# A Mixture-of-Experts Stage on One Core: the 32 Overflow Slots of a Wide Expert Computed Tile by Tile with Its 64 Regular Slots

### Which function is being tuned?

```python
D_MODEL, SEQ, N_EXPERTS, TOP_K, D_EXPERT = 1024, 256, 32, 4, 1024

def moe_ffn(x, w_router, b_router, w1, b1, w2, b2):
    xt = x.reshape(-1, d)
    logits = (xt @ w_router + b_router).astype(F32)
    top_val, top_idx = lax.top_k(logits, TOP_K)
    top_w = jax.nn.softmax(top_val, axis=-1)
    comb = jnp.einsum("nk,nke->ne", top_w, jax.nn.one_hot(top_idx, N_EXPERTS, dtype=F32))
    for e in range(N_EXPERTS):
        hidden = xt @ w1[e] + b1[e]                      # w1[e]: 1024 x 2048
        gate = jnp.minimum(hidden[:, :D_EXPERT], 7.0)
        lin = jnp.clip(hidden[:, D_EXPERT:], -7.0, 7.0)
        act = gate * jax.nn.sigmoid(1.702 * gate) * (lin + 1.0)
        out = out + comb[:, e:e + 1] * (act @ w2[e] + b2[e])   # w2[e]: 1024 x 1024
```

### What does the change do?

A wide expert (count above 64) now has a block of its own in front of the loop that holds the whole expert. Its first 32 overflow slots are computed along with the 64 regular ones: their gather and transposed weights come first, then each w1 tile serves both sets of slots before `w1_used` is counted, and the second layer of the 32 slots lies between the halves of the regular one. A regular expert is the old code, with a branch to the common end behind it. Passes above 96 stay as they were. VectorE and ScalarE get the matching steps.

```diff
# TensorE
+            def choose_wide(e):
+                pe.wait_ge(sm["z_chosen"], 1)
+                for t in range(ST):
+                    tr(kb_[:, 256 + t * P:256 + (t + 1) * P], pwx[:, t, :])
+                for k in range(DC):
+                    for t in range(ST):
+                        ins = mm(kb_[:, 32 * k:32 * k + 32], lhsT=h[:, t, k * P:(k + 1) * P], rhs=pgx[:, t, 0:32], start=t == 0, stop=t == ST - 1)
+                ins.then_inc(sm["z_gathered"], 1)
+
+            def first_layer_wide(e, tokens):
...
+                for j in range(W1C):
+                    s = (NT + j) % W1C
+                    pe.wait_ge(tile_in[s], 16 * (tile_total[s] + e + 1))
+                    for k in range(2):
+                        for o, c in base:
+                            mm(o, lhsT=tokens(2 * j + k), rhs=w1s[:, s, 2048 * k + c:2048 * k + c + 512], ...)
+                    if j == 0:
+                        pe.wait_ge(sm["z_in"], 1)
+                    for k in range(2):
+                        for o, c in more:
+                            ins = mm(o, lhsT=xTx[:, 32 * (2 * j + k):32 * (2 * j + k) + 32], rhs=w1s[:, s, 2048 * k + c:2048 * k + c + 256], ...)
+                    yield ins
...
-            def expert(e):
+            def expert(e, wide):
...
+                if wide:
+                    pe.wait_ge(sm["xt_ready"], min(2 * p + 2 + par, NE))
+                    choose_wide(e)
+                for ins in first_layer_wide(e, tokens) if wide else first_layer(e, tokens, SLOTS):
                     ins.then_inc(sm["w1_used"], 1)
...
+                if wide:
+                    pe.wait_ge(sm["actT_ready"], 2 * e + 1)
+                    pe.wait_ge(sm["z_act"], 1)
+                    for j in range(2):
+                        ins = tr(ka[:, 256 + j * P:256 + (j + 1) * P], gmz[:, j * P:(j + 1) * P])
+                    ins.then_inc(sm["z_turned"], 1)
                 for n in second_layer(e, SLOTS, (0, 1, 4, 5, 2, 3, 6, 7)):
                     if n == 0 or n == 4:
+                        if n and wide:
+                            pe.wait_ge(sm["z_actT"], 1)
+                            second_layer_wide(e)
                         pe.wait_ge(sm["actT_ready"], 2 * e + n // 4 + 1)
                 n.then_inc(sm["y_filled"], 1)
+                if wide:
+                    pe.wait_ge(sm["z_ys"], 1)
+                    for t in range(ST):
+                        for k in range(2):
+                            mm(acc[t][k][:, :], lhsT=ptwx[0:32, t, :], rhs=ysx[0:32, 512 * k:512 * k + 512], ...)
...
             for e in range(NE):
                 nc.switch_bb(f"pe_wide{e}", parent=entry)
                 cnt = count_of(pe, e)
-                overflow(e, 32)
                 with pe.If(cnt > 96):
                     overflow(e, 32)
...
-                pe.br(f"pe_expert{e}")
+                expert(e, True)
+                pe.br(f"pe_done{e}")
             nc.switch_bb("pe_experts", parent=entry)
             for e in range(NE):
-                pe.br_cond(count_of(pe, e) > 64, on_true=f"pe_wide{e}", on_false=f"pe_expert{e}")
-                nc.switch_bb(f"pe_expert{e}", parent=entry)
-                expert(e)
+                pe.br_cond(count_of(pe, e) > 64, on_true=f"pe_wide{e}", on_false=f"pe_narrow{e}")
+                nc.switch_bb(f"pe_narrow{e}", parent=entry)
+                expert(e, False)
+                pe.br(f"pe_done{e}")
+                nc.switch_bb(f"pe_done{e}", parent=entry)
```

The same two loops change on VectorE and ScalarE. VectorE's part of a wide expert:

```diff
+                if wide:
+                    V.tensor_scalar(gmz, kd[:, 0:256], 7.0, None, ALU.min).then_inc(sm["z_clamped"], 1)
                 for k in range(2):
...
                     V.scalar_tensor_tensor(act_tok[:, c], ln_[:, c], 1.0, gm[:, c], ALU.add, ALU.mult).then_inc(sm["act_ready"], 1)
+                if wide:
+                    V.tensor_scalar(lnz, kd[:, 256:512], 7.0, -7.0, ALU.min, ALU.max)
+                    V.tensor_tensor(gmz, gmz, sgz, ALU.mult).then_inc(sm["z_swish"], 1)
+                    V.scalar_tensor_tensor(gmz, lnz, 1.0, gmz, ALU.add, ALU.mult).then_inc(sm["z_act"], 1)
```

More of the change, by code:

```diff
@@ L253, in build @@
         wr = arena[:, 10, 512:768].rearrange("p (k e) -> p k e", k=DC)
+        gmz, sgz, lnz = arena[:, 12, 768:1024], arena[:, 12, 512:768], arena[:, 10, 512:768]
+        actTz = arena[:, 10, 768:1024].rearrange("p (f c) -> p f c", f=8)
         comb = arena[:, 6, 0:64].rearrange("p (t e) -> p t e", t=2)
@@ L319, in build @@
                  "sig_ready swish_ready act_ready turned actT_ready y_filled ys_ready all_scattered "
-                 "x_pg x_gathered x_xt x_hidden x_clamped x_sig x_swish x_act x_turned x_actT x_weights x_ptw x_y x_ys").split()
+                 "x_pg x_gathered x_xt x_hidden x_clamped x_sig x_swish x_act x_turned x_actT x_weights x_ptw x_y x_ys "
+                 "z_chosen z_gathered z_in z_clamped z_sig z_swish z_act z_turned z_actT z_y z_ys").split()
         sm = {n: sem(n) for n in names}
@@ L762, in overflow @@
                 ins.then_inc(sm["x_ys"], 1)
-            def expert(e):
+            def expert(e, wide):
                 p, par = e // 2, e % 2
+                if wide:
+                    act.wait_ge(sm["z_gathered"], 1)
+                    act.sem_clear(sm["z_gathered"])
+                    A(xTx[:, 0:256], kb_[:, 0:256], ACT.Copy)
+                    A(ptwx[0:32], kb_[0:32, 256:512].rearrange("p (t c) -> p t c", t=2), ACT.Copy).then_inc(sm["z_in"], 1)
                 for k in range(2):
@@ L768, in expert @@
                     A(sg[:, 256 * k:256 * k + 256], gm[:, 256 * k:256 * k + 256], ACT.Sigmoid, scale=1.702).then_inc(sm["sig_ready"], 1)
+                if wide:
+                    act.wait_ge(sm["z_clamped"], 1)
+                    act.sem_clear(sm["z_clamped"])
+                    A(sgz, gmz, ACT.Sigmoid, scale=1.702).then_inc(sm["z_sig"], 1)
                 for k in range(2):
@@ L776, in expert @@
                     tokens_in(p + 1, par)
+                if wide:
+                    act.wait_ge(sm["z_turned"], 1)
+                    act.sem_clear(sm["z_turned"])
+                    A(actTz.rearrange("p (g j) c -> p j g c", g=4), ka[:, 256:512].rearrange("p (j g c) -> p j g c", j=2, g=4),
+                      ACT.Copy).then_inc(sm["z_actT"], 1)
+                    act.wait_ge(sm["z_y"], 1)
+                    act.sem_clear(sm["z_y"])
+                    for g in range(4):
+                        ins = A(ysx[0:32, 256 * g:256 * g + 256], kb_[32 * g:32 * g + 32, 0:256], ACT.Copy)
+                    ins.then_inc(sm["z_ys"], 1)
                 act.wait_ge(sm["y_filled"], e + 1)
@@ L786, in _ @@
                 cnt = count_of(act, e)
-                overflow(32)
                 with act.If(cnt > 96):
@@ L793, in _ @@
                     act.nop()
-                act.br(f"act_expert{e}")
+                expert(e, True)
+                act.br(f"act_done{e}")
             nc.switch_bb("act_experts", parent=entry)
             for e in range(NE):
-                act.br_cond(count_of(act, e) > 64, on_true=f"act_wide{e}", on_false=f"act_expert{e}")
-                nc.switch_bb(f"act_expert{e}", parent=entry)
-                expert(e)
+                act.br_cond(count_of(act, e) > 64, on_true=f"act_wide{e}", on_false=f"act_narrow{e}")
+                nc.switch_bb(f"act_narrow{e}", parent=entry)
+                expert(e, False)
+                act.br(f"act_done{e}")
+                nc.switch_bb(f"act_done{e}", parent=entry)
             for t in range(ST):
@@ L1141, in overflow, with expert @@
                 V.tensor_copy(ptwx[0:width], kc[0:width, 0:256].rearrange("p (t c) -> p t c", t=2)).then_inc(sm["x_ptw"], 1)
-            def expert(e):
+            def expert(e, wide):
                 p, par = e // 2, e % 2
+                if wide:
+                    for t in range(ST):
+                        V.tensor_scalar(pwx[:, t, :], io1[:, 64:192], rk[:, 0, t, e:e + 1], comb[:, t, e:e + 1], ALU.is_equal, ALU.mult)
+                        ins = V.tensor_scalar(pgx[:, t, 0:32], io1[:, 64:96], rk[:, 0, t, e:e + 1], None, ALU.is_equal)
+                    ins.then_inc(sm["z_chosen"], 1)
                 if par == 0:
@@ L1161, in expert @@
                     V.scalar_tensor_tensor(act_tok[:, c], ln_[:, c], 1.0, gm[:, c], ALU.add, ALU.mult).then_inc(sm["act_ready"], 1)
+                if wide:
+                    V.tensor_scalar(lnz, kd[:, 256:512], 7.0, -7.0, ALU.min, ALU.max)
+                    dve.wait_ge(sm["z_sig"], 1)
+                    dve.sem_clear(sm["z_sig"])
+                    V.tensor_tensor(gmz, gmz, sgz, ALU.mult).then_inc(sm["z_swish"], 1)
+                    dve.wait_ge(sm["z_swish"], 1)
+                    dve.sem_clear(sm["z_swish"])
+                    V.scalar_tensor_tensor(gmz, lnz, 1.0, gmz, ALU.add, ALU.mult).then_inc(sm["z_act"], 1)
             choose(0)
@@ L1167, in _ @@
                 cnt = count_of(dve, e)
-                overflow(e, 32, 64)
```

(76 more changed lines are left out.)

### What does the profiler show before the change?

The page is one execution under the profiler, slowest core; times in us unless marked ns, Lnnn a source line. Parts: engine busy times, 40 slices in busy tenths (PEclk is TensorE's granted clock), DMA queues, the critical chain, the costliest instruction groups (busy, mean ns, idle before and its releaser), DMA issues.

```text
span 1509.9 us, 17600 instructions
## 1 busy us (share of the span) xinstructions
PE 1357.1 (90%) x7448; PEld 706.6 (47%) x7448; DVE 407.8 (27%) x856; ACT 274.8 (18%) x483; POOL 114.3 (8%) x31
## 2 busy tenths in 40 slices
PE   5985898999989999889988899987889998999985
PEld 5975897876543333333334333334434334334321
DVE  4599788334411111011011111110101011101103
ACT  4343235530111111011101110110001101011101
POOL 2062564200000000000000000000000000000000
PEclk9997998999989999999998999997889998999998
DMA  8563222267659999999999499995819999599991
GB/s 285 104 168 98 92 86 83 67 213 264 229 215 374 415 418 419 417 415 419 417 417 413 182 395 416 418 416 210 324 59 398 417 415 394 212 395 417 417 419 61
DMA packets 112600, 452.65 MB, mean 300 GB/s; under 512 B 14376, under 2 KB 42280, under 8 KB 79176
## 3 DMA queue, kind: packets, MB, share of 16 engines
q1 hardware_dynamic: 112488, 451.16, 76.4%
HBM read 448.52 MB, written 2.62 MB: 299 GB/s over the span
## 4 chain that ended last, share of the span: by engine, by line
PE 58%; DMA 25%; DVE 10%; ACT 2%; issue 2%; POOL 1%; another core or an unknown queue 1%; SPq 0%; DVEq 0%; ACTq 0%
DMA w1s<-w_dram 24%; PE bank L1508 22%; PE bank L1520 9%; PE bank L1501 3%; PE bank L1424 3%; PE bank L1485 2%; PE bank L1230 2%; PE bank L1231 2%; PE bank L1232 2%; PE bank L1530 2%; PE bank L1432 2%; DVE w2s L932 2%; PE bank L1196 1%; PE bank L1559 1%; PE bank L1325 1%
## 5 line engine op out<-in xcount | busy, mean ns | idle before, releaser
L1508 PE MATMUL bank<-w1s,arena 128*64 128x512 f32 (+1 forms) x2560 | 491.2, 567 | 34.6 <-DMA w1s<-w_dram 34.5
L1508 PEld LDWEIGHTS bank<-w1s,arena 128*64 128x64 f32 (+1 forms) x2560 | 163.8, 137 | 360.9 <-issue 284.7
L1154 DVE TENSOR_SCALAR arena<-bank 128x256 f32<-128x256 f32 x64 | 24.2, 420 | 780.1 <-PE bank L1508 780.1
L1230 PE MATMUL bank<-hT_hi,w_hi 128*128 128x256 f32 x416 | 121.5, 292 | 5.2 <-DVE hT_lo L854 2.9
L1520 PE MATMUL bank<-gh,arena 128*64 128x512 f32 (+1 forms) x704 | 124.4, 537 | 1.7 <-ACT arena L756 1.7
L768 ACT ACTIVATE arena<-arena 128x256 f32<-128x256 f32 x64 | 23.9, 417 | 548.6 <-DVE arena L1154 548.6
L1231 PE MATMUL bank<-hT_lo,w_hi 128*128 128x256 f32 x416 | 118.7, 285 | 0.0
L1232 PE MATMUL bank<-hT_hi,w_lo 128*128 128x256 f32 x416 | 118.6, 285 | 0.0
L1520 PE MATMUL bank<-w2s,arena 128*64 128x512 f32 (+1 forms) x576 | 117.2, 572 | 0.6 <-ACT arena L756 0.6
L331 POOL TENSOR_TENSOR w_lo<-raw_w,w_hi 128x2048 fp32r<-128x2048 f32 x21 | 100.3, 4779 | 169.3 <-ACT w_hi L497 169.3
L932 DVE SCALAR_TENSOR_TENSOR w2s<-lngb,chp,w2s 128x256 f32<-128x256 f32 x120 | 87.7, 801 | 1.9 <-DVE arena L983 1.2
(11 more groups left out here) (245 smaller groups left out, 1059.8 us busy)
## 6 DMA issues: line engine op xcount, KB each, us to landing
w1s<-w_dram SPq DMA_DIRECT2D x128, 2048.0 KB, 22.5
w2s<-w_dram SPq DMA_DIRECT2D x32, 2048.0 KB, 19.9
gh<-w_dram SPq DMA_DIRECT2D x32, 2048.0 KB, 19.2
raw_w<-w_in_dram SPq DMA_DIRECT2D x24, 1024.0 KB, 5.2
w1s<-wo_dram SPq DMA_DIRECT2D x2, 2048.0 KB, 15.2
lngb<-lnp_dram SPq DMA_DIRECT2D x3, 1024.0 KB, 6.4
raw_w<-w_in_dram SPq DMA_DIRECT2D x8, 256.0 KB, 4.5
w1s<-wb_dram SPq DMA_DIRECT2D x1, 2048.0 KB, 7.9
```

The source lines that it names most:

```text
L1230: mm(o, lhsT=hi[:, k, j], rhs=hT_hi[:, k, :], start=k == 0, stop=False)
L1508: ins = mm(o, lhsT=tokens(2 * j + k), rhs=w1s[:, s, 2048 * k + c:2048 * k + c + cols], start=False, stop=j == W1C - 1 and k == 1, skip_gro ...
```

### What were the times without the change?

| what | value |
|---|---|
| time, median of 3 runs | 1509.98 us (1504.95 to 1513.37) |
| the profiled execution: own time / span | 1511.84 us / 1509.9 us |
| TensorE matmul busy | 1357.1 us (90%) |
| VectorE / ScalarE / GpSimd busy | 407.8 / 274.8 / 114.3 us |
| HBM read | 448.52 MB, mean 299 GB/s over the span |
| chain that ended last | PE 58%, DMA 25%, DVE 10%, ACT 2%, issue 2% |
| one w1 tile (2 MB), issue to landing | 22.5 us median, x128 |
| w1 layer matmuls, 64 slots (L1508) | 128*64 128x512, 414.9 us busy |
| w1 layer matmuls, 32 slots (L1508) | 128*32 128x256, x512, 35.2 us busy |

### What was predicted before the run?

Weights were to bound regular experts and TensorE the wide ones; 9.0 us saved less added costs left a net 6.5 us for each wide expert, four times that 26 us, giving 1484 us, range 1466 to 1502.

### Faster or slower?

The edit saved 0.77% of the run time.

The changed kernel takes 1498.47 us (median of 20 runs, 1486.64 to 1503.95) where the kernel before takes 1509.13 us (20 runs). The ratio is 0.9923, with a 95% interval of 0.9904 to 0.9941: faster by 0.8%, or 10.7 us, where 26 us were forecast. The profiled execution has a span of 1493.0 us, where it was 1509.9 us.

What follows compares the result with a forecast made beforehand.

Steps and rivals of the forecast that it cites:

- the weights set the pace in regular experts: Regular experts without a wide one near: 417 GB/s, about 30.1 us for one expert's weights, TensorE alone 27.1 us.
- TensorE does so at and behind a wide expert: At a wide expert TensorE holds all four w1 buffers; the five experts behind it have some 23 us of idle DMA.
- what TensorE saves there counts in full: The loop's end waits for weights, so DMA idle time anywhere before it was to count in full.
- the waits of the serial pass: Extra pass, to go: activations 3.5 less 0.7 us, copies of y 5.4 less 3.6 us, token copy 0.6 us.
- the second spell at half clock: Eight matmuls in 4.69 us with the slower scatter at a wide expert; about 3.8 us together were to go.
- the activations now take about 1 us longer: Added at each wide expert: 1 us for VectorE's later results and the extra transposes.
- the transposed weights: Added at each wide expert: 0.5 us for the transposed weights.
- the jump back: Return from the wide block: 1 us added for each wide expert, as the jump is now less covered.
- The branch behind each regular expert: At 2.9 us each, some 12 TensorE-paced regular experts would lose 35 us, giving 1519 us; held unlikely; slower overall 0.13.
- the jump with its 3 us of idleness: Entry to each wide expert: was to stay, counted with the gather at half clock as 7.0 us.
- the whole gather at half clock: Gather behind each wide expert's entry: was to stay at half clock, counted with the jump as 7.0 us.

### Why the forecast of the direction held and the size did not

What bounds the kernel here. The forecast said that the weights set the pace in regular experts, that TensorE does so at and behind a wide expert, and that what TensorE saves there counts in full. That was right, and three edits show it almost one to one, within the 4 to 5 us by which the medians are uncertain: moving the never-run passes for counts above 96 out of line took 23.4 us of entry waits away and 22.8 us off the time; emptying them on TensorE took away 17.1 us and 16.3 us; putting the check for those counts first in the old kernel added 20.3 us and 21.4 us.

What the interweaving saves. The forecast listed the waits of the serial pass (for activations, for the copies of y, for the token copy) and the second spell at half clock, 9.0 us for each wide expert. They are gone in the trace: at the fourth wide expert, from the first w1 tile to the end of the extra scatter, TensorE runs at a granted clock of 1.00, the full 2.4 GHz level, with under 1 us of idleness. In the changed kernel the slow spell came back once, behind the third wide expert, where the extra scatter took 4.42 us and the next bias 3.61 us, against 3.62 and 1.87 us behind the first. Two added terms were right: the activations now take about 1 us longer, and the transposed weights cost 0.69 us where 0.5 us was forecast. The third, 1 us for the jump back, came out at nothing: the extra scatter ends at 1306.57 us, and the next expert's bias starts there. The branch behind each regular expert, the feared way to a slower kernel, shows no gap either: 1161.94 us is both the end of a second layer and the start of the next expert's bias.

The step that failed is this: "What stays or comes: the jump with its 3 us of idleness". The forecast carried the jump over unchanged, and it did not stay what it was. Before, the entries to the four wide experts cost TensorE 17.0 us in all; in the changed kernel they cost 33.5 us, three of them 10.2 to 10.4 us each and the one that follows straight on another wide expert 2.7 us. **The main cause of the small gain is a second far jump at the head of the wide block, which took back 16.5 us.** Taking the 32-slot pass out of the block moved the check for counts above 96, and the 284 matmuls that it skips, to the very front. In each of the three long waits three instruction packets move on TensorE's queue, where one moved in the waits of some 3 us. In the old block the same skip came behind a whole pass, and no gap shows behind that pass. Why it was free there is not settled: at the fourth wide expert the pass's last eight matmuls ran from 1288.2 to 1292.9 us, and no instruction packet of TensorE moved between 1285 and 1319 us. Any fetch for the skip or the jump back was done before that, or there was none. With those passes moved out of line and nothing else changed, the kernel took 1475.67 us, a gain of 2.25% (34.7 us against the 1510.34 us of the kernel before beside it) where the change as made brings 0.8%. With the check put first in the old kernel, that one took 1531.69 us.

The Trainium skill, "Runtime: NRT & Kernel Launch", section "Instruction fetch mechanics", states that instructions are prefetched in sequence in 16 KiB blocks and that a taken branch whose target lies outside the loaded window has to fetch the target first. The runs agree as far as they show it: packets of about 16.4 KB on the instruction queue, three of them at the fourth entry in the changed kernel and one with the passes out of line. The Trainium skill, "Advanced Engine Details and Errata", section "Control Flow Timing", puts the branch instruction itself at some 51 ns, 108 ns with a compare. The branches behind the regular experts, which show no gap, are in line with that.

The remaining terms come out near the forecast, if anything better. Over all four wide experts 26 us were forecast with the entries as they were. The change as made gained 10.7 us and lost 16.5 us at the entries, which leaves 27.2 us for the interweaving. With the passes out of line the gain is 34.7 us, of which 6.9 us come from the entries, 10.1 us where the old kernel had 17.0; that leaves 27.8 us. In the traces, which are of single executions, it is more: from the end of the second layer before a wide expert to the start of the next regular expert's bias, the stretches of all four took 262.9 us before, 248.8 us after, and 221.1 us with the passes out of line, so that without the entries 30.6 and 34.9 us were saved. For the fourth alone they took 64.3, 63.5 and 58.3 us. Some of the surplus is the clock. The forecast kept the whole gather at half clock; with the passes out of line it took 5.21 and 5.49 us at the second and third wide expert, against 6.67 us at the first and fourth. How the rest divides was not measured.

What stays open: why one of the four entries still waited 8.5 us when TensorE's skipped body was emptied, why the skip was free in the old block, and why the profiled execution with the passes out of line reaches the first wide expert some 6 us later than the changed kernel's (802.4 against 796.2 us, the end of the first layer before it). That difference arises ahead of all code that was changed. From there to the end this execution is 29.1 us shorter for 23.4 us less waiting, so the close match of the medians is in part chance.

### What carries over to other kernels?

When work is moved out of a block that is jumped to, look at what the block now begins with: a rarely taken body at its head turns the check into a second far jump while the engine has no work. Put rare code out of line so that the common path falls through. A jump that can't be avoided may be cheaper behind queued work: with the passes out of line, the entry straight behind the extra scatter of the wide expert before showed no wait, the other three 3.3 us; more than this entry was not tried. In the trace, an idle stretch whose releaser is "remote" or "issue" while every producer has long finished is to be read beside the packets of the instruction queues.

### What did the runs show of the hardware?

The cost of a far jump comes in steps. Over the twenty entries in the five traces, VectorE stood idle for 1.4 to 1.7 us, for 6.3 to 7.5 us, or for 10.6 to 11.1 us. TensorE shows 0, 2.3 to 3.6, or 8.5 to 10.4 us at the same places. With one packet on its instruction queue during the wait TensorE waited 2.3 to 3.6 us, with two 8.5 us (once), with three 9.9 to 10.4 us. At the fourth entry of the changed kernel the three packets start at 1242.7, 1248.6 and 1249.6 us; in the kernel before, the first two start at 1257.6 and 1263.2 us, nearly as far apart, but there the gather had begun at 1260.9 us. At the fourth entry the weights flowed at 404 GB/s before and 410 GB/s after; whether the fetches would be faster with an idle DMA was not tried.

The gather behind an entry mostly runs at half clock, and a longer wait does not make it slower. The granted clock fell from 1.00 during the 10.1 us wait, to a mean of 0.68, and was 0.50 (1.2 GHz) in the gather behind it, where 32 matmuls took 6.67 us. But behind the 2.7 us wait of the same kernel's third entry the same 32 took 6.67 us too. With the passes out of line they took 6.67 us twice and 5.21 us once behind waits of 3.3 us, and 5.49 us at a mean clock of 0.61 where TensorE had not waited at all. So the clock's share of an entry can't be read from its wait.
